# Recurrent heads pipelined: the next head's convolution read from PSUM between the output additions, both output slabs summed in PSUM, two gate slabs loaded in another order

### What does this kernel compute?

```python
def causal_dwconv(x, w, b):                       # CONV_WIDTH = 4
    S = x.shape[1]
    xp = jnp.pad(x, ((0, 0), (CONV_WIDTH - 1, 0), (0, 0)))
    return sum(w[j] * xp[:, j:j + S] for j in range(CONV_WIDTH)) + b

def even_mixer(h, ...):
    p = jnp.einsum('bsd,de->bse', h, w_in)
    da_q, da_k, da_v, da_z, ml_qk, ml_v, ml_i, ml_f, ml_o, ml_z = _split(p, EVEN_SIZES)
    ...                                           # attention heads give y_a
    qk = jax.nn.silu(causal_dwconv(ml_qk, conv_w, conv_b))
    ml_q, ml_k = _split(qk, (ML_HEADS * ML_QK_DIM, ML_HEADS * ML_QK_DIM))   # 4 heads, 128 wide
    hm = mlstm_chunkwise(ml_q, ml_k, ml_v, ml_i + b_igate, ml_f + b_fgate)  # values 256 wide, 8 chunks of 128
    hm = hm * jax.nn.sigmoid(ml_o)
    hm = rmsnorm(hm, ml_head_g)
    y_b = hm * jax.nn.silu(ml_z)
    y = jnp.concatenate([y_a, y_b], axis=-1)
    return jnp.einsum('bse,ed->bsd', y, w_out)    # each head: two slabs of 128 rows of w_out
```

### What does the change do?

In each head but the last, the output slabs are summed in PSUM, tile by tile (`ml_out` with `out_pass`), so that there are 16 additions in place of 32. Between them VectorE makes the eight steps of the next head's two convolutions, straight from PSUM banks 0 and 1, with shifted column ranges in place of the padded copy. The copies to `xp` and the padding are gone. The scale of the queries is folded into three other operations. For head 0 the query convolution stands ahead of the results of the last attention head, and the key convolution behind its output additions. In a head, the first value block is turned in the middle of the second value projection, and the second one in the middle of the first quarters of the output gate, so the last two chunks of the recurrence have no quarter behind them. Of each head's gate slabs the second z slab goes through the third slab buffer (`C`), as does the second output slab. Later slabs are renumbered accordingly (`T_SV`, `T_SG` and so on).

```diff
# SyncE
+            def load_head(h, last=False):
+                n, row = IN_ML + 8 * h + 2, IN_ML + 10 * h + 2
+                for s in range(3):
+                    load_in(n + s, s % 2, row + s)
+                load_c(C_ML + 2 * h, w_in, row + 5)
+                for s in range(3, 5):
+                    load_in(n + s, s % 2, row + s)
+                if not last:
+                    for s in range(5, 7):
+                        load_in(n + s, s % 2, row + (s + 1))
+                load_c(C_ML + 2 * h + 1, w_in, row + (7 if last else 9))
+                load_in(n + (5 if last else 7), 1, row + (6 if last else 8))
+
             with sp.Fori(0, ML_HEADS - 1) as h:
-                for s in range(10):
-                    load_in(IN_ML + 10 * h + (2 + s), s % 2)
-            for s in range(8):
-                load_in(IN_SV - 8 + s, s % 2)
+                load_head(h)
+            load_head(ML_HEADS - 1, last=True)
...
# GpSimd
+            def split_slab(h, s):
+                split_in(IN_ML + 8 * h + (2 + s), s % 2, 4 * h + (IN_ML + 2 + s) // 2)
+
+            def split_head(h, last=False):
+                for s in range(2):
+                    split_slab(h, s)
+                causal_decays(h)
+                split_slab(h, 2)
+                split_c(C_ML + 2 * h)
+                for s in range(3, 6 if last else 7):
+                    split_slab(h, s)
+                split_c(C_ML + 2 * h + 1)
+                if not last:
+                    split_slab(h, 7)
+
             with pool.Fori(0, ML_HEADS - 1) as h:
-                for s in range(10):
-                    split_in(IN_ML + 10 * h + (2 + s), s % 2, 5 * h + (IN_ML + 2 + s) // 2)
-                    if s == 1:
+                split_head(h)
+            split_head(ML_HEADS - 1, last=True)
+            split_in(T_SV, 0, T_SV // 2)
...
# TensorE
                     for n, (slot, r_h, r_l) in enumerate(slabs):
                         mm = three(BANK[4 + t % 4], whi[slot][:, d, :], wlo[slot][:, d, :], r_h[:, half_of(e)], r_l[:, half_of(e)],
                                    n == 0, n == len(slabs) - 1)
+                        if last and d == KT - 1 and ends is not None:
+                            mm.then_inc(ends[n].sem, 1)
                     if last and d == KT - 1:
-                        mm.then_inc(in_mm.sem, 2)
+                        if ends is None:
+                            mm.then_inc(in_mm.sem, 2)
...
             def ml_head(h, last=False):
-                pe.wait_ge(m_x.sem, m_x.at(h, 0))
-                project(IN_ML + 10 * h + 2, 0)
-                pe.wait_ge(m_x.sem, m_x.at(h, 1))
+                n, cn = IN_ML + 8 * h + 2, C_ML + 2 * h
 
                 def turn_keys():
                     pe.wait_ge(out_ev.sem, out_ev.at(OUT_ML + 2 * h - 1))
                     pe.wait_ge(m_silu.sem, m_silu.at(h, 1))
                     turn_tiles(PS[2], lambda b: kt[:, b * P:(b + 1) * P], m_ktr.sem)
 
-                project(IN_ML + 10 * h + 3, 1, between=turn_keys)
+                def turn_values(e):
+                    pe.wait_ge(m_vt.sem, m_vt.at(h, e))
+                    turn_tiles(PS[e], lambda b: (mt, kt)[e][:, b * P:(b + 1) * P], m_vtr.sem)
+
+                pe.wait_ge(m_conv.sem, m_conv.at(h, 3))
+                project(n, 0, between=turn_keys)
                 pe.wait_ge(m_qkl.sem, m_qkl.at(h, 1))
                 for c in range(NC):
                     cols = slice(c * CHUNK, (c + 1) * CHUNK)
                     mm = three(PS[3][:, cols], mk_hi[:, cols], mk_lo[:, cols], mq_hi[:, cols], mq_lo[:, cols], True, True)
                 mm.then_inc(m_s.sem, 1)
-                pe.wait_ge(m_vt.sem, m_vt.at(h, 0))
-                turn_tiles(PS[0], lambda b: mt[:, b * P:(b + 1) * P], m_vtr.sem)
-                pe.wait_ge(m_vt.sem, m_vt.at(h, 1))
-                turn_tiles(PS[1], lambda b: kt[:, b * P:(b + 1) * P], m_vtr.sem)
+                pe.wait_ge(m_conv.sem, m_conv.at(h, 7))
+                project(n + 1, 1, between=lambda: turn_values(0))
+                pe.wait_ge(m_vl.sem, m_vl.at(h, 3))
+                project_quarter(n + 2, 0, 0)
+                turn_values(1)
+                project_quarter(n + 2, 0, 1)
 
                 def state_part(c):
                     if c >= 2:
...
+                        project_quarter(n + 2 + (c + 2) // 4, (c + 2) // 4, (c + 2) % 4)
                 pe.wait_ge(m_ot.sem, m_ot.at(h, 0))
-                project(IN_ML + 10 * h + 6, 0)
+                project(n + 4, 0)
                 for e in range(2):
                     pe.wait_ge(m_ot.sem, m_ot.at(h, e))
                     if e == 0:
                         pe.wait_ge(m_hm.sem, m_hm.at(h))
                     turn_tiles(PS[2 + e], lambda b: (xp[:, b * P:(b + 1) * P], mt[:, b * P:(b + 1) * P])[e], m_otr.sem)
-                project(IN_ML + 10 * h + 7, 1)
+                project(cn, C, c_split, c_mm, 1)
 
                 def turn_outputs():
                     pe.wait_ge(m_n.sem, m_n.at(h))
@@ -1148,23 +1180,21 @@
...
-                for e in range(0 if last else 2):
-                    pe.wait_ge(m_yl.sem, m_yl.at(h, e))
-                    if e == 0:
-                        pe.wait_ge(m_y.sem, m_y.at(h, 1))
-                    project_out_in(IN_ML + 10 * h + (10 + e), OUT_ML + 2 * h + e, my_hi[e], my_lo[e], e)
+                        project(n + 5 + e, 1 - e, bank=e, between=None if e else turn_outputs)
+
+            def ml_out(h, passes, out0):
+                pe.wait_ge(m_yl.sem, m_yl.at(h))
+                pe.wait_ge(in_split.sem, in_split.at(out0))
+                pe.wait_ge(c_split.sem, c_split.at(C_ML + 2 * h + 1))
+                slabs = [(1, my_hi[0], my_lo[0]), (C, my_hi[1], my_lo[1])]
+                for e in range(2):
+                    out_pass(OUT_ML + 2 * h, e, e * KT, slabs, False, passes[e], last=(e == 1), ends=(in_mm, c_mm))
 
             with pe.Fori(0, ML_HEADS - 1) as h:
                 ml_head(h)
+                ml_out(h, (nothing, nothing), IN_ML + 8 * h + 9)
             ml_head(ML_HEADS - 1, last=True)
-
             pe.wait_ge(m_z.sem, m_z.at(ML_HEADS - 1))
-            pe.wait_ge(m_y.sem, m_y.at(ML_HEADS - 1, 1))
-            for e in range(2):
-                pe.wait_ge(m_yl.sem, m_yl.at(ML_HEADS - 1, e))
...
# ScalarE
+            def ml_queries(h):
+                act.wait_ge(m_conv.sem, m_conv.at(h, 3))
+                act.activation(mt[:], mt[:], ACT.Silu).then_inc(m_silu.sem, 1)
+                act.wait_ge(m_silu.sem, m_silu.at(h, 0))
+                act.activation(mq_hi[:], mt[:], ACT.Copy, scale=ML_QK ** -0.5).then_inc(m_qkh.sem, 1)
+
             def ml_qk(h, first=False):
-                if not first:
+                if first:
+                    ml_queries(h)
+                    act.wait_ge(out_ev.sem, out_ev.at(OUT_ML - 1))
+                else:
                     act.wait_ge(m_yl.sem, m_yl.at(h - 1))
-                n = IN_ML if first else IN_ML + 10 * h - 2
-                act.wait_ge(in_mm.sem, in_mm.at(n))
-                act.activation(xp[:, CONV - 1:], PS[0], ACT.Copy).then_inc(m_x.sem, 1)
-                act.wait_ge(out_ev.sem, out_ev.at(OUT_ML + 2 * h - 1))
...
-                act.wait_ge(m_conv.sem, m_conv.at(h, 3))
-                act.wait_ge(in_mm.sem, in_mm.at(n + 1))
-                act.activation(xp[:, CONV - 1:], PS[1], ACT.Copy).then_inc(m_x.sem, 1)
-                act.activation(mt[:], mt[:], ACT.Silu).then_inc(m_silu.sem, 1)
+                if not first:
+                    ml_queries(h)
                 act.wait_ge(m_conv.sem, m_conv.at(h, 7))
                 act.activation(kt[:], kt[:], ACT.Silu).then_inc(m_silu.sem, 1)
-                act.wait_ge(m_q.sem, m_q.at(h, 0))
-                act.activation(mq_hi[:], mt[:], ACT.Copy).then_inc(m_qkh.sem, 1)
                 act.wait_ge(m_silu.sem, m_silu.at(h, 1))
                 act.activation(mk_hi[:], kt[:], ACT.Copy).then_inc(m_qkh.sem, 1)
                 act.wait_ge(m_dt.sem, m_dt.at(h))
                 act.activation(decay_t[:], decay_t[:], ACT.Exp, scale=-1.0).then_inc(m_de.sem, 1)
                 act.wait_ge(m_kw.sem, m_kw.at(h))
                 act.activation(kw_hi[:].rearrange("p c k -> p (c k)"), xp[:, 0:T], ACT.Copy).then_inc(m_kwh.sem, 1)
-                act.wait_ge(m_q.sem, m_q.at(h, 1))
+                act.wait_ge(m_q.sem, m_q.at(h))
                 act.activation(mi_hi[:], mt[:], ACT.Copy).then_inc(m_qkh.sem, 1)
...
             def ml_gate(h, e):
-                act.wait_ge(in_mm.sem, in_mm.at(IN_ML + 10 * h + (6 + e)))
+                if e == 0:
+                    act.wait_ge(in_mm.sem, in_mm.at(IN_ML + 8 * h + 6))
+                else:
+                    act.wait_ge(c_mm.sem, c_mm.at(C_ML + 2 * h))
                 act.activation(ml_z[e][:], PS[e], ACT.Silu).then_inc(m_z.sem, 1)
...
-                    if c == 4:
-                        act.wait_ge(in_mm.sem, in_mm.at(IN_ML + 10 * h + 4))
+                    if c == 2:
```

(150 more changed lines are left out.)

39 lines of the change are left out of this document (17 added, 22 removed).

### What did one profiled run look like?

How to read it: one execution, slowest core, us unless ns; L and a number is a source line. 1 busy time by engine, 2 the same in 40 slices (tenths; PEclk the granted TensorE clock), 3 DMA queues, 4 the chain that set the end, 5 groups by cost and what they waited for, 6 DMA issues and landing times.

```text
span 3089.2 us, 38600 instructions
## 1 busy us (share of the span) xinstructions
PE 2871.4 (93%) x14394; PEld 2286.8 (74%) x14394; DVE 1457.0 (47%) x2227; ACT 784.4 (25%) x1396; POOL 1198.3 (39%) x560
## 2 busy tenths in 40 slices
PE   6999999999979899999978999898879999999997
PEld 2578888888857677777756787787658878888885
DVE  7433333333364455565555474737351044444444
ACT  3420000000053333333331323222333332112112
POOL 0254444444423322222221333433264365655554
PEclk8999999999989999999999999898889999999998
DMA  8111111111111001011001111111232221111113
GB/s 368 62 55 48 48 48 47 50 47 50 42 69 41 22 28 34 27 34 34 27 28 28 35 48 41 54 34 48 82 103 89 81 82 55 55 68 54 54 61 116
DMA packets 58222, 185.26 MB, mean 60 GB/s; under 512 B 17300, under 2 KB 17428, under 8 KB 55976
## 3 DMA queue, kind: packets, MB, share of 16 engines
q1 hardware_dynamic: 37152, 152.68, 14.7%
q10 hardware_dynamic: 21000, 31.61, 2.9%
HBM read 163.22 MB, written 21.05 MB: 60 GB/s over the span
## 4 chain that ended last, share of the span: by engine, by line
PE 78%; DVE 12%; issue 5%; ACT 4%; POOL 1%; DMA 1%; DVEq 0%; ACTq 0%; POOLq 0%; SPq 0%
PE ps L605 24%; PE ps L607 23%; PE ps L606 23%; PE ps L924 2%; PE ps L728 1%; PE ps L935 1%; PE ps L673 1%; DVE acc L1886 1%; DVE tree L1768 1%; DVE stat L2017 1%; PE ps L779 1%; DVE da_p L2028 1%; PE ps L691 1%; DVE ml_t L2152 1%; DVE da_al L2037 1%
## 5 line engine op out<-in xcount | busy, mean ns | idle before, releaser
L466 POOL TENSOR_TENSOR slab_hi<-slab_raw,zero 128x1024 fp32r<-128x1024 f32 x227 | 442.2, 1948 | 1515.2 <-PE ps L607 1423.5
L605 PE MATMUL ps<-h_hi,slab_hi 128*128 128x512 f32 x2512 | 1003.5, 399 | 20.6 <-DVE h_lo L1849 13.9
L606 PE MATMUL ps<-h_lo,slab_hi 128*128 128x512 f32 x2512 | 988.2, 393 | 0.0
L607 PE MATMUL ps<-h_hi,slab_lo 128*128 128x512 f32 x2512 | 987.8, 393 | 0.0
L468 POOL TENSOR_TENSOR slab_lo<-slab_raw,slab_hi 128x1024 fp32r<-128x1024 f32 x227 | 574.1, 2529 | 17.9
L605 PEld LDWEIGHTS ps<-h_hi,slab_hi 128*128 128x128 f32 x2512 | 477.9, 190 | 132.2 <-issue 19.2
L607 PEld LDWEIGHTS ps<-h_hi,slab_lo 128*128 128x128 f32 x2512 | 477.1, 190 | 102.5
L606 PEld LDWEIGHTS ps<-h_lo,slab_hi 128*128 128x128 f32 x2512 | 478.5, 190 | 94.8
L1886 DVE TENSOR_TENSOR acc<-ps,acc 128x512 f32<-128x512 f32 x448 | 294.1, 687 | 56.9 <-PE ps L607 55.0
L1893 DVE TENSOR_TENSOR ffn_p<-ps,ffn_g 128x1024 f32<-128x1024 f32 x22 | 26.9, 1225 | 454.5 <-PE ps L607 448.8
L1884 DVE SCALAR_TENSOR_TENSOR resid<-ps,mod,resid 128x512 f32<-128x512 f32 x320 | 212.5, 743 | 0.0
(11 more groups left out here) (298 smaller groups left out, 3854.3 us busy)
## 6 DMA issues: line engine op xcount, KB each, us to landing
slab_raw<-w_in SPq DMA_DIRECT2D x168, 512.0 KB, 3.5
mod_big<-mod_w SPq DMA_DIRECT2D x12, 2048.0 KB, 12.5
slab_raw<-w_c SPq DMA_DIRECT2D x43, 512.0 KB, 3.6
res_scr<-resid ACTq DMA_DIRECT2D x4, 2048.0 KB, 7.4
resid<-res_scr ACTq DMA_DIRECT2D x2, 4096.0 KB, 12.8
gv_scr<-sg_t ACTq DMA_DIRECT2D x16, 512.0 KB, 2.6
slab_raw<-gv_scr SPq DMA_DIRECT2D x16, 512.0 KB, 3.5
resid<-x_t SPq DMA_DIRECT2D x2, 2048.0 KB, 16.6
```

The source lines that it names most:

```text
L466: pool.tensor_tensor(hi, raw[slot][:], zeros, ALU.add).then_inc(hi_done.sem, 1)
L605: pe.matmul(dst, w_h, r_h, start=first, stop=False, skip_group_check=True)
L606: pe.matmul(dst, w_h, r_l, start=False, stop=False, skip_group_check=True)
L607: return pe.matmul(dst, w_l, r_h, start=False, stop=last, skip_group_check=True)
```

### How long did it take before?

| | before |
|---|---|
| time, median of 3 runs | 3091.01 us (3090.86 to 3093.03) |
| profiled execution, its own time | 3090.89 us |
| its span in the profile | 3089.2 us |
| TensorE matmul (PE) busy | 2871.4 us, 93% |
| VectorE (DVE) busy | 1457.0 us, 47% |
| GpSimd (POOL) busy | 1198.3 us, 39% |
| ScalarE (ACT) busy | 784.4 us, 25% |
| chain that ended last | PE 78%, DVE 12%, issue 5%, ACT 4% |
| TensorE's granted clock, mean | 0.963 of full speed |

### What happened to the run time?

Run time stayed within half a per cent, down by 0.38%.

The changed kernel takes 3079.6 us (median of 8 runs, 3076.26 to 3084.61), where the kernel before took 3092.22 us beside it (8 runs). The ratio is 0.9962, with a 95% interval from 0.9951 to 0.9972: faster by 0.4%. The gain of 12.6 us is a third of the 37 us that were forecast, and the time lies outside the stated range.

A forecast was written before the change was run, and what follows sets the result against it. TensorE was taken to bound the kernel except at each head's start, where VectorE's chain outlasts the value projections. The terms 3 x 11 + 6 - 1 - 1 = 37 us less gave 3054 us, between 3044 and 3068 in 8 cases of 10.

The forecast's parts named there:

- 8.2 us to waits and 4.9 us to the low clock: At the start of one of heads 1 to 3 before the change: TensorE's waits and slow clock lose some 13 us.
- the forecast of 11 us: Heads 1 to 3: each was to become 11 us shorter, entering the sum as 3 x 11.
- VectorE has room: Output pass: 16 additions of 0.69 us and 8 steps of about 1.3 us, some 21.5 us; TensorE's matmuls take as long.
- The rival: Output pass: additions and convolution steps alternate unevenly, TensorE stalls and drops to the low level, 3118 us; slower: chance 0.03.
- The step that failed: Left in a head after the change: a wait near 1 us at the last chunk, now and then another of 1 us.
- 17 to 20: Head's start: VectorE's remaining chain takes 17 to 20 us, ending before TensorE needs the values at about 21 us.
- its own 14 us: Head's start: two convolutions, copy and silu, about 14 us of VectorE's chain, move ahead of it.
- forecast to gain 6 us: Head 0: it loses about 8 us before the change, and 6 us of gain enters the sum.
- the delay of the last attention result: Before head 0: the query convolution delays the last attention result by about 1 us.
- The second 1 us: In the sum 3 x 11 + 6 - 1 - 1: the last 1 us taken off, with no source named.

### Why the forecast time was too low by 26 us

**The main cause.** The change gained 12.6 us and not 37 because it put a quarter of the output gate into PSUM bank 0 right behind the second value projection, while ScalarE's program reads the turned values out of that bank only after a copy that waits for that same projection. TensorE stood still for up to 3.5 us in each of the four heads, 13.8 us in all, and its granted clock fell to the 1.2 GHz level behind it. With ScalarE's two operations exchanged, and nothing else, the kernel took 3056.6 us in place of 3079.6, within 3 us of the forecast of 3054 us.

**What bounds the head's start.** The forecast said that before the change VectorE's chain outlasts the value projections, and that a head loses 8.2 us to waits and 4.9 us to the low clock. The runs bear this out. The period of a head was 139.6 us before and is 128.5 us with the exchange, 11.1 us less, which is the forecast of 11 us for each of these heads; waits of 1.7 us are left.

**What carries the gain.** The forecast had the two convolutions move into the output pass, where VectorE has room. The additions take 0.69 us of every 1.37 us there, and a step of 1.27 us fits into two such gaps, with 0.27 us to spare in most pairs of tiles. The wait of up to 5.8 us for the copied values went away. With the eight steps put behind the additions, the changed kernel took 3105.5 us, 15 us more than the kernel before took beside it and 25.9 us more than with the steps between the additions. So the interleaving is worth more than the whole change. That kernel still has the 3.5 us of wait in each head, so it does not show what the halved additions, the missing copies and the missing padding are worth by themselves; that was not run. The rival, an uneven alternation that makes TensorE stall in the pass, did not occur: no wait stands in it.

**The step that failed.** It was "What stays is a wait near 1 us at the last chunk, [...] and now and then another of 1 us". Those two waits are there, 1.2 and 0.5 us. But the forecast followed the chain on VectorE only up to the last low part of the queries. That part indeed ends in time: VectorE's chain behind the additions, 29.4 us before, took 13.7 us (the forecast had 17 to 20, though its own 14 us taken from 29.4 leave 15.4), and TensorE turned the first value block without a wait in heads 1 to 3. The forecast did not follow the next readers of that bank: high part on ScalarE, then low part on VectorE, and only then the next projection into the bank. ScalarE, idle for 10.55 us, had the high part behind the copy of bank 1 in its order.

In the forecast's sum this is the term of 11 us for each of the heads 1 to 3, which is 13 us of losses before less some 2 us left. What was left in heads 1 and 2 was 3.5 + 1.2 + 0.5 us of waits and 1.9 us of low clock, 7.1 us, and these heads gained 5.6 and 5.9 us. The exchange gave back 5.3 to 5.4 us in each of them, 6.4 us in head 0 and in head 3, where the low level lasted longer (a granted clock of 0.66 from 2122 to 2132 us behind the wait of head 3, 0.83 from 1854 to 1864 us behind that of head 1), and 23.0 us in all.

**The last head.** The forecast gave it 11 us like heads 1 and 2; it gained 1.1 us. Some 6.4 us of this is the same wait and the low clock behind it: with the exchange head 3 takes 133.7 us in place of 140.1. Another 3.7 us comes from the new order of slabs, which the forecast gave no term. The second output slab goes through the third buffer, which is free only when the second z projection ends, and the first slab of the next layer stood behind it in GpSimd's program. So both were split during VectorE's eight scalings, and these took 9.77 us in place of 5.98. With the next layer's slab split first, the scalings took 5.98 us, TensorE's wait 5.3 us in place of 9.0, and the head 136.4 us. The Trainium skill, in "SBUF — State Buffer", section "Who interferes with whom", says that a `tensor_scalar` in a 2-port mode and a GpSimd operation lock each other out for the whole instruction; the trace agrees, as one scaling of 256 columns took 0.34 us alone and up to 2.50 us beside a slab.

**Head 0.** It was forecast to gain 6 us, less 1 us for the delay of the last attention result. There was no delay: VectorE had been idle for 5.1 us at that place, which the query convolution fills. But head 0 became longer by 2.1 us, counted from the last low part of the attention (1674.6 to 1789.9 us before, 1673.5 to 1790.9 after). Its key convolution still runs behind the attention's additions, so the turn of the keys waits 1.6 us and the values 0.6 us, and the wait of 3.5 us comes on top. With the exchange the same stretch is 111.0 us, 4.3 us less than before, against 6 forecast.

**The account.** 23.0 us of the 25.6 us that the forecast was too low come from the one wait. That the kernel with the exchange comes within 3 us of 3054 us is partly luck. It still has the 3.7 us of the last head, so head 3 gained 7.5 us and not 11, and head 0 gained 4.3 us. In its profiled run 3.6 us were gained outside the four heads, ahead of head 0 and behind the mark of head 3, for which the forecast has no term; single runs of one kernel lie up to 8 us apart. The second 1 us that the forecast's sum takes off is given no source there, and no run shows it. The exchange and the other slab order were not tried together.

### What carries over to other kernels?

When work is moved forward on one engine, write down for each PSUM bank who writes it next and who must have read it by then, and follow every reader in the program order of its own engine, however idle that engine is. An idle in-order engine can hold a ready operation behind one whose input comes much later; here the exchange of two such operations was worth 23 us, nearly twice the whole change. Work that is to be hidden belongs between operations that wait for another engine in a fixed rhythm, and its size should be held against the gap of that rhythm, tile by tile.

### What did the runs show of the hardware?

A single wait of 3.52 us of a TensorE that had been busy before it brought the low clock: starts of 512-column matmuls lay 0.23 us apart ahead of the wait and 0.43 us apart behind it, and this cost 1.8 to 1.9 us on top of the wait in heads 1 and 2. With the value turns put back to their old place, waits of 0.39 and 2.38 us with eight transposes between them brought it too, for some 3.5 us (starts 0.43 us apart again). The wait of 1.23 us in the last chunk of the same head cost only itself, with a granted clock of 1.00 from 1882 to 1902 us, on both sides of it.

The same step of the query convolution ran beside the same GpSimd operation (the low part of a slab) in two kernels. It reads two tensors. From SBUF, before the change, it took 3.17 us, and this in each of heads 1 to 3; from PSUM, with the steps put behind the additions, it took 1.28 us:

```profile
1967.65 3.17 DVE L2152 SCALAR_TENSOR_TENSOR ml_t<-ml_xp,par,ml_t 128x1024 f32<-128x1024 f32 x1 [0.16 <-DVE ml_t L2148]
1834.99 1.28 DVE L2179 SCALAR_TENSOR_TENSOR ml_t<-ps,par,ml_t 128x1023 f32<-128x1023 f32 x1 [0.15 <-DVE ml_t L2175]
```

With no slab beside it such a step took 1.28 us from SBUF as well. The first step of a convolution, which reads one tensor, took 1.33 us from PSUM; from SBUF it took 0.81 us alone and 1.01 to 1.33 us beside a slab. So reading PSUM cost at most 0.5 us for each convolution, saved a ScalarE copy of 1.03 us, and kept one step from being stretched by 1.9 us in each of heads 1 to 3. In the changed kernel the split meets the eight small scalings of the decays behind the output pass instead: they took 3.85 us beside it in head 1, and 1.65 us before with no slab beside them.
